# First four outputs of the next projection, accumulated chunk by chunk inside a LayerNorm

**Profile.** How to read it: one execution, slowest core, us unless ns; L and a number is a source line. 1 busy time by engine, 2 the same in 40 slices (tenths; PEclk the granted TensorE clock), 3 DMA queues, 4 the chain that set the end, 5 groups by cost and what they waited for, 6 DMA issues and landing times.

```text
span 3928.0 us, 35457 instructions; the slowest of 8 cores (3894.8 to 3928.0 us)
## 1 busy us (share of the span) xinstructions
PE 3220.1 (82%) x14816; PEld 1446.2 (37%) x14816; DVE 1222.7 (31%) x1110; ACT 898.6 (23%) x855; POOL 266.1 (7%) x238
## 2 busy tenths in 40 slices
PE   2668869397939999999787877677939999999993
PEld 1334424142414444444333333233414444444441
DVE  0444472604261111111115363514261111111116
ACT  1566280511051010000103272331051000010103
POOL 1010000000000000000000000000000000000000
PEclk9889989798979999999989988889979999999997
DMA  9898437141616565656485536333525665666642
GB/s 129 109 131 106 65 43 150 22 65 23 77 18 76 71 79 69 77 71 78 55 113 110 85 43 139 43 44 42 61 25 65 75 76 73 77 73 77 75 57 86
DMA packets 487373, 289.79 MB, mean 74 GB/s; under 512 B 8880, under 2 KB 470832, under 8 KB 487216
## 3 DMA queue, kind: packets, MB, share of 16 engines
q0 software_dynamic: 477856, 253.84, 51.6%
q1 hardware_dynamic: 9360, 33.69, 2.4%
HBM read 524.55 MB, written 16.78 MB: 138 GB/s over the span
## 4 chain that ended last, share of the span: by engine, by line
PE 76%; DVE 9%; ACT 7%; DMA 3%; issue 3%; another core or an unknown queue 1%; DVEq 0%; POOL 0%; ACTq 0%; POOLq 0%
PE pd L233 74%; ACT xf L249 3%; DVE G L464 2%; DMA ring<-w_in 2%; ACT B L249 2%; DVE G L466 1%; DVE G L623 1%; DVE G L458 1%; DMA ring<-w_ff 1%; ACT xb L249 1%; ACT L249 1%; PE pd L309 1%; PE pd L291 1%; PE pd L445 1%
## 5 line engine op out<-in xcount | busy, mean ns | idle before, releaser
L233 PE MATMUL pd<-xb,ring 128*128 128x512 bf16 x6912 | 1528.2, 384 | 365.6 <-ACT xb L249 228.8
L233 PE MATMUL pd<-tb,ring 128*128 128x512 bf16 x6400 | 1410.9, 384 | 122.9 <-DMA ring<-w_ff 38.9
L233 PEld LDWEIGHTS pd<-xb,ring 128*128 128x128 bf16 x6912 | 681.7, 99 | 1204.7 <-issue 414.4
L233 PEld LDWEIGHTS pd<-tb,ring 128*128 128x128 bf16 x6400 | 631.8, 99 | 900.8 <-issue 165.1
L249 ACT ACTIVATE G<-pd 128x1024 f32<-128x1024 f32 x128 | 131.1, 1024 | 1450.5 <-PE pd L233 1450.5
L644 DVE TENSOR_TENSOR tb<-G 128x1024 bf16<-128x1024 f32 x128 | 156.9, 1225 | 748.8 <-ACT G L249 748.8
L249 ACT ACTIVATE B<-xf 128x1024 bf16<-128x1024 f32 x128 | 130.2, 1048 | 788.5 <-PE pd L447 597.5
L485 DVE TENSOR_TENSOR xf<-xf,pd 128x1024 f32<-128x1024 f32 x96 | 117.2, 1221 | 603.4 <-PE pd L233 603.4
L482 DVE SCALAR_TENSOR_TENSOR xf<-xf,pd 128x1024 f32<-128x1024 f32 x96 | 117.2, 1221 | 568.5 <-PE pd L233 568.5
L223 POOL DMA_DIRECT2D ring<-w_ff x128 | 146.1, 1142 | 1802.4 <-PE pd L233 1802.4
L346 DVE SCALAR_TENSOR_TENSOR xf<-xf,ppar 128x1024 f32<-128x1024 f32 x96 | 123.3, 1284 | 245.7 <-ACT xf L249 238.6
(11 more groups left out here) (82 smaller groups left out, 1099.7 us busy)
## 6 DMA issues: line engine op xcount, KB each, us to landing
ring<-w_ff POOLq DMA_DIRECT2D x128, 1024.0 KB, 10.4
ring<-w_in POOLq DMA_DIRECT2D x32, 1024.0 KB, 9.7
ring<-w_out POOLq DMA_DIRECT2D x16, 1024.0 KB, 10.0
xf<-xT SPq DMA_DIRECT2D x32, 512.0 KB, 11.6
ring<-w_q POOLq DMA_DIRECT2D x16, 1024.0 KB, 9.6
ring<-w_o POOLq DMA_DIRECT2D x16, 1024.0 KB, 9.9
outT<-xf SPq DMA_DIRECT2D x32, 512.0 KB, 2.6
ring<-w_k POOLq DMA_DIRECT2D x8, 1024.0 KB, 31.2
```

Of the source, the lines that this page charges most:

```text
L233: ins = e.matmul(PD[di][:, tt * 512:tt * 512 + n], lhsT=l, rhs=rhs_fn(k, tt), start=(k == 0), stop=(k == nk - 1))
```

**Old kernel.**

| | before |
|---|---|
| time, median of 3 runs | 3931.08 us (3928.16 to 4025.41) |
| the profiled execution's own time | 3929.51 us |
| its span, slowest core (all cores) | 3928.0 us (3894.8 to 3928.0) |
| TensorE matmul busy | 3220.1 us, 82% |
| VectorE busy | 1222.7 us, 31% |
| ScalarE busy | 898.6 us, 23% |
| chain that ended last, by engine | TensorE 76%, VectorE 9%, ScalarE 7%, DMA 3%, issue 3% |

**Reference program.**

```python
def layer_norm(x, g, b):
    mu = jnp.mean(xf, axis=-1, keepdims=True)
    var = jnp.mean(jnp.square(xf - mu), axis=-1, keepdims=True)
    y = (xf - mu) * lax.rsqrt(var + LN_EPS)
    return y * g + b
...
y = hybrid_mixer(x, ...)                    # ends with @ w_out
x = layer_norm(ALPHA * x + y, ln1_g, ln1_b)
y = memory_cross_attention(x, mem, ...)     # begins with q = x @ w_q, ends with @ w_o
x = layer_norm(ALPHA * x + y, ln2_g, ln2_b)
y = square(relu(x @ w_ff1)) @ w_ff2         # hidden width 8192
x = layer_norm(ALPHA * x + y, ln3_g, ln3_b)
```

**Patch.** Two of the three LayerNorms of a pass are given a `pipe`: the weights of the next projection, its first column and the way in which its outputs are evicted. They load that projection's first two blocks, and after each chunk of `xb` they issue that chunk's share of the first four outputs: eight matmuls that accumulate into the four `pd` buffers. The four are evicted at the end, and the loop of the projection begins at its fifth output.

```diff
-        def layer_norm(li, last, t0):
+        def layer_norm(li, last, t0, pipe=None):
...
             cg = C_LN + 32 * li
+            NG = 4
+            if pipe is not None:
+                pw, pcol, pevac = pipe
+                pslots = [load_block(pw, 0, pcol), load_block(pw, 0, pcol + BW)]
             for c in range(KC):
...
                     act(xb[:, c, :], G[ti][:], AF.Identity, [R_G[ti], R_PP], [R_XB[c]],
                         bias=col(pp, cg + 16 + c), scale=col(pp, cg + c))
+                    if pipe is not None:
+                        def fnp(e, c=c):
+                            ins = None
+                            for g in range(NG):
+                                for tt in range(2):
+                                    ins = e.matmul(PD[g][:, tt * 512:(tt + 1) * 512],
+                                                   lhsT=ring[:, pslots[g // 2], c, (g % 2) * 128:(g % 2) * 128 + 128],
+                                                   rhs=xb[:, c, tt * 512:(tt + 1) * 512],
+                                                   start=(c == 0), stop=(c == KC - 1))
+                            return ins
+                        P.op("pe", fnp, reads=[R_XB[c], R_RING[pslots[0]], R_RING[pslots[1]]], writes=R_PD)
...
+            if pipe is not None:
+                for g in range(NG):
+                    pevac(g, g)
+                state["d"] = 3
...
-            layer_norm(0, False, t0)
+            def q_evac(c, di):
+                act(tb[:, c, :], PD[di][:, :], AF.Copy, [R_PD[di]], [R_TB[c]])
+
+            layer_norm(0, False, t0, pipe=(w_q, 0, q_evac))
 
             slot = None
-            for c in range(KC):
+            for c in range(4, KC):
...
-                act(tb[:, c, :], PD[di][:, :], AF.Copy, [R_PD[di]], [R_TB[c]])
+                q_evac(c, di)
...
-            layer_norm(1, False, t0)
+            def ff1_evac(j, di):
+                gi = j % 2
+                act(G[gi][:], PD[di][:, :], AF.Relu, [R_PD[di]], [R_G[gi]])
+                dve(lambda e, j=j, gi=gi: e.tensor_tensor(out=tb[:, j, :], in0=G[gi][:], in1=G[gi][:], op=ALU.mult),
+                    [R_G[gi]], [R_TB[j]])
+
+            layer_norm(1, False, t0, pipe=(w_ff1, 0, ff1_evac))
 
             for r in range(4):
                 slot = None
-                for j in range(KC):
+                for j in range(4 if r == 0 else 0, KC):
...
-                    gi = j % 2
-                    act(G[gi][:], PD[di][:, :], AF.Relu, [R_PD[di]], [R_G[gi]])
-                    dve(lambda e, j=j, gi=gi: e.tensor_tensor(out=tb[:, j, :], in0=G[gi][:], in1=G[gi][:], op=ALU.mult),
-                        [R_G[gi]], [R_TB[j]])
+                    ff1_evac(j, di)
```

**Predicted.** It took TensorE's idle wait for LayerNorm chunks as the bound: 27.9 - 1.7 - 1.3 + 1.5 = 26.4 us, four times, about 105 us: 3931 - 105 = 3826 us. It predicted 3828 us, range 3814 to 3858.

**Effect.** Run time went down by 2.8%.

| | before | after |
|---|---|---|
| time, median of all runs | 3933.22 us (10 runs) | 3824.74 us (8 runs) |
| time, median of the runs compared | 3929.8 us (6 runs) | 3822.4 us (6 runs) |
| ratio, 95% interval | | 0.9724 (0.9712 to 0.9737) |
| span of core 5 in the profiled executions | 3928.0 us | 3816.5 us |

The kernel became 2.8% faster, some 107 us. The second row, the ratios and the times measured in the experiments leave out executions in which the cores of a die ran at a lower clock than the others.

The account below looks back on a forecast made before the run.

Parts of the forecast that it names:

- The moved matmuls take 27.9 us off the path: Behind each LayerNorm followed by a projection: 128 of 512 matmuls, 0.218 us each, move into TensorE's idle stretch, saving 27.9 us.
- They fit into the chunks: While the LayerNorm's chunks are written: eight matmuls cost 1.74 us against 2.6 us a chunk; 3.5 us at half clock.
- a rise of the clock to 0.86 within 5 us of work: Earlier profile reading: unbroken TensorE work raised the granted clock from half to 0.86 within 5 us, so early backlog clears.
- The last chunk's eight matmuls: At each LayerNorm's end: eight matmuls must still follow the last xb chunk, giving back 1.7 us of the saving.
- The fifth output waits 1.3 us for the first eviction: At the projection loop's start: 1.03 us of eviction and some handover, 1.3 us in all, lost from the saving.
- The cold start: At the projection's start after idling: 520 matmuls took 115.22 us instead of 113.2; hiding this gains about 1.5 us.
- Slower if the two blocks released together came back too late: Weight blocks in each projection: stalls of 38.9 us would add 4 x 12.5 us, some 3981 us; slower given 0.02.
- A clock that stays at half in the chunks: TensorE during the LayerNorm's chunks: clock never rises, ending near 3890 us, within 2%; that outcome was given 0.07.

**Why the prediction was right.**

The forecast was 3828 us, and the median is 3824.74 us; faster by over 2% was given 0.91, and it came. The sum of its terms was 3826 us; for the 2 us between the two the prediction gives no reason.

The cause of the gain, shown: 128 of the next projection's 512 matmuls run while VectorE and ScalarE write the LayerNorm's chunks, a stretch in which TensorE had been idle. This saved 26.4 to 27.3 us at each of the four places (two LayerNorms, two passes), 107.4 us together. With the same code and order but these matmuls held back to the last chunk, the kernel took 3943.3 us, and the idle wait of 57 us stood in the trace again. With half as many matmuls moved, it took 3868.4 us, a bit more than half of the gain.

Point by point:

- *The moved matmuls take 27.9 us off the path behind each LayerNorm.* Right. At the warm rate after (384 in 83.05 us, 0.2163 us each) they are worth 27.7 us. The Trainium skill, "TensorE: Matmul & The Clock Gate" (section "Wait — 56ns, not 53.3ns?"), gives 215.7 ns from start to start for 512 columns at the full clock; the trace agrees.
- *They fit into the chunks, because the backlog of the first chunks brings the clock up.* Right, and seen: in the second pass's first LayerNorm 40 matmuls without a break in 11.8 us, at a granted clock of 0.50 and then 0.86, and from the sixth chunk on 1.89 us of work and 0.6 to 0.8 us of waiting a chunk at 1.00. The LayerNorm itself was not slowed: from the start of its reciprocal to the start of the last chunk's second ScalarE operation it took 49.94 us before and 49.96 us after (first pass, ahead of w_q). One reading behind this step was off: the row that was to show a rise of the clock to 0.86 within 5 us of work begins at 2580.00 us, and the projection's first matmul at 2575.66 us, so by that row the rise took longer.
- *The last chunk's eight matmuls come back with 1.7 us.* Measured 1.89 us. The estimate took the spacing of a stream (0.22 us a matmul); an eviction waits for the end of the last one, and a single matmul's record is 0.38 us long.
- *The fifth output waits 1.3 us for the first eviction.* Measured 1.26 us: 1.03 us of ScalarE and the handovers on both sides. All four buffers are filled at once, so none is free when the chunks end; with two outputs moved two buffers stayed free, and this wait was gone.
- *The cold start, the projection's first matmuls at half clock after the idle stretch, is hidden and gives back 1.5 us.* Too small: the prediction's own two figures, 115.22 and 113.2 us, lie 2.0 us apart. 512 matmuls behind the idle stretch took 112.7 us, and at the warm rate they are 110.7 us: 2.0 us ahead of w_ff1. Ahead of w_q it is 2.7 us (115.12 us for 520, against 112.41 us in the kernel in which TensorE was kept busy). With TensorE kept busy by matmuls of no use, and nothing moved, the kernel gained 7 us in all (ratio 0.9982, 0.9968 to 0.9996). So the clock is a small part of the gain, as the sum had it.
- *Slower if the two blocks released together came back too late.* Did not happen. The only wait for the MLP's weights, w_ff, is the single one that was there before (38.9 us before, 40.6 us after), and the projections ran through: 384 matmuls at 0.2163 us each leave no gap.
- *A clock that stays at half in the chunks would leave about 3890 us.* Did not happen with eight matmuls a chunk. With four a chunk (two outputs moved) the clock stayed at half in the stretch followed here, and that cost about 1 us there.

The sum came to 26.4 us for each of the four places; the trace shows 27.2, 26.5, 27.3 and 26.4 us, together 107.4 us against the 105.6 us of four times the sum. The errors of single terms are small and partly cancel, and so far the closeness is luck: over the four places the cold start gave 3.4 us more than its term, while the moved matmuls and the last chunk's eight gave 1.6 us less than theirs.

**What to carry to other kernels.**

Where a stage hands out its result in chunks and the next matmul names all of them as inputs, look at how long TensorE waits for the last chunk and turn the loop around: accumulate several outputs side by side, chunk by chunk. The gain is the number of moved matmuls times their warm spacing, less the last chunk's share and the first eviction, provided that a chunk's matmuls take less time than a chunk (1.89 us of 2.56 us here). Before counting on it, see that the weights already lie in the ring when the stretch begins (the DMA share here was 0.00), and that nothing behind the projection waits for something else, or the time would only move there; no run here shows that case.

**What the runs showed of the hardware.**

Two kernels that both pause between the chunks were granted different clocks. In the changed kernel, with eight matmuls a chunk, the granted clock of the second pass's first LayerNorm on core 5 was 1.00 from the sixth chunk on, and the eight took 1.89 us. In the kernel with only two outputs moved, four matmuls a chunk, it was 0.50 on core 1 for the whole 36.9 us up to the last chunk of the first pass's first LayerNorm, and the four took 1.87 us. What the engine did before differs: with eight, it had first worked through five chunks without a break (three to five at the other places and cores), while with four it had a gap of 0.4 to 0.8 us from the first chunk on. Such a start is not the whole account, and no run here tests it by itself: in one of the 32 stretches with four a chunk, on core 4, the clock rose and fell back by turns (0.84 in one window of 5.0 us, 0.50 in the next of 5.5 us), and why it did so is open. The Trainium skill, "TensorE: Matmul & The Clock Gate" (section "What's actually happening"), knows two levels, 1.2 and 2.4 GHz. The traces agree: 0.50 and 1.00 of full speed, with values between them in windows in which the clock changed (0.50, 0.84 and 1.00 in three windows that follow each other where the projection of the kernel with two outputs starts).
